# Sending 110 instead of 106 tokens through the row path of a mixture of single-neuron experts, with a shorter top-16 search

## The chip, the cores and the metric

The program runs on one core of a Trainium2 chip, as one launch. The metric is the device time of that launch in microseconds, the median of several executions. Times inside the program come from one profiled execution and count from the start of its span. TensorE, VectorE (DVE), ScalarE (ACT), GpSimd (POOL) and SyncE (SP) each run their own instruction list and meet on semaphores; 16 DMA engines move data, fed by queues of SP, ACT and POOL.

## The reference, cut to what matters

256 tokens of width 1024 pass through a first block (two kinds of attention, a gated merge and a product-key mixture of experts called PEER) and then a second block of two layers (mixers, cross attention and feed-forward nets). Everything is float32. The change lies in PEER:

```
q = (ht @ w_q).reshape(T, 8, 256)
s1 = einsum('thd,nd->thn', q[..., :128], sub_k1)      # 128 keys
s2 = einsum('thd,nd->thn', q[..., 128:], sub_k2)
v1, i1 = top_k(s1, 16);  v2, i2 = top_k(s2, 16)
cand = v1[..., :, None] + v2[..., None, :]            # 16 x 16 = 256 sums
vals, pos = top_k(cand, 16)
experts = i1 * 128 + i2 at pos                        # one of 16384
gates = softmax(vals)
a = einsum('cd,chkd->chk', x, expert_u[experts])
out = einsum('chk,chkd->cd', gelu(a) * gates, expert_v[experts])
```

So each token takes 8 x 16 = 128 experts out of 16384, and each expert is one row of `expert_u` and one row of `expert_v`, 1024 numbers each.

## The kernel before, in words

**Two ways through PEER.** The 256 tokens are split. The first DENSE = 150 tokens go the dense way: TensorE multiplies them with all 16384 rows of u, ScalarE applies GELU into `H`, VectorE multiplies H with gates that are zero for experts not chosen, and TensorE multiplies with all rows of v. The last SPARSE = 106 tokens go the row way: GpSimd fetches only the chosen rows by indirect DMA, 128 at a time (one for each partition), and VectorE does the arithmetic. A *dot* (`row_dots`, L1926) multiplies a fetched 128 x 1024 block of u rows with the tokens' inputs and sums along the row; an *add* (`row_adds`, L2047, the first of a set L2043) adds a block of v rows times a weight to a running sum.

**How rows are laid on partitions.** The last 64 tokens (SPARSE_A) have two partitions each and 64 pairs (of token and expert) a partition. The 42 tokens before them (SPARSE_B) have three partitions each, 126 of the 128, and 43 pairs a partition. So there are CHUNKS = 64 + 43 = 107 fetches of u rows and as many of v rows, into ROWS = 7 buffers (`fetched`). A fetch into a buffer waits until the operation seven places before it is done (`dot_ready`, `row_added`). The sums of the partitions of one token are put together at the end by a small matmul with a 0/1 matrix (`fold`, `fold_b`, L1051).

**The weight stream.** SP loads all large weights in slots of 128 x 2048 float32 (1.05 MB) into a ring of four, in the order of use. 64 slots of u and 64 of v are the expert stage. Each holds two blocks of 128 experts; a block is eight float32 matmuls, which stand in the trace as two records each, with DENSE moving columns: `up_block` L928 and `down_block` L936, 2048 records each.

**The order of the work.** TensorE: query projections, key scores, `sparse_rows` (turns the row tokens' inputs so that each partition holds its token's input), the transposed residual, keys and values of the second layer's cross attention (`k1`, `v1`, `k0b`), then the expert stage: 64 u blocks in a loop, 64 u blocks mixed with the gate matmuls of the first half (`mixed(0)`, L949), 64 v blocks with those of the second half (`mixed(1)`), 64 v blocks in a loop. Then `ab_pool`, `ab_v`, `ab_u` (L1019, L1030, L1038) for the first half of the tokens, the fold (L1051), and the same for the second half.

VectorE's list is written out by hand and interleaves three things: the routing (top 16 by MAX8, FIND_INDEX8 and MATCH_REPLACE8 in `best16`, the sums in `candidates` L1938, the index arithmetic in `pick`), the one-hots and gates for the dense tokens (`one_hots` L2080 to L2083, `apply_gates` L2090), and the dots and adds. The constants DOTS_* and TURNS_* say how many dots and adds go into each place. Tile 1 (tokens 128 to 255) is routed first, as its rows are needed: heads 0 to 3, a pick, the pairs to GpSimd (`stage_rows(0)`), then heads 4 to 7 with four dots each, a pick, `stage_rows(1)`. Tile 0 follows, all heads at once, with dots between the steps. By DOTS_FIRST = 70 dots the routing is done, and TensorE, which needs the one-hots from its 65th block on, waits for `e_ready`. After the second half of the gates come the remaining dots and all adds but the last LAST_ADDS = 14, then `residual(0, q)` (L2121), which TensorE's `ab_pool` waits for, then the last 14 adds, for which the fold waits.

GpSimd's list: the first pairs are copied from upper to lower partitions (`rows_of`, L2515), then 96 fetches of u, 64 of v, 11 of u, 43 of v; after fetch ROWS + DOTS_EARLY it takes the second half of the pairs, and after ROWS + DOTS_GATES four copies (L2546, L2548) that bring gates and the pairs of the 42 tokens.

ScalarE evicts the matmuls of the k1, v1 and k0b stages and applies the GELUs of the expert stage (L1437).

What paces the fetches is this wait of GpSimd's list, and its like for v:

```
if m >= ROWS:
    pool.wait_ge(dot_ready, m - ROWS + 1)
```

## Time and profile before

| | us |
|---|---|
| median of three runs (1749.55, 1750.46, 2243.38) | 1750.46 |
| the profiled execution's own time | 1749.03 |
| its span | 1747.2 |
| TensorE busy | 1719.6 (98%) |
| VectorE busy | 1108.3 (63%) |
| ScalarE busy | 240.8 (14%) |
| GpSimd busy | 308.2 (18%) |
| moved by DMA | 439.64 MB, mean 252 GB/s |
| the weight stream (SP's queue) | 305.15 MB |
| GpSimd's queue | 125.92 MB |
| TensorE's granted clock, mean | 0.997 of full speed |

Busy time is the time in which an engine works on something; TensorE's matmuls are pipelined, so its busy time also holds time in which the next weights are loaded. A row of the timeline has the start, the duration, engine, line, operation and tile, and in brackets the idle time before it with what ended that. "Landing" is the time from the issue of a DMA to the arrival of its last byte.

### The profile page before, as it was taken

The page shows a single profiled execution, that of the slowest core. Times are in us where ns is not written, and L with a number is a line of the kernel's source. Part 1 is how long each engine was busy: PE and PEld are TensorE (multiplying, and loading weights), DVE is VectorE, ACT ScalarE, POOL GpSimd, SP SyncE. Part 2 cuts the span into 40 slices and gives each one's busy share as a digit, 9 for nine tenths or more (in the row PEclk, how much of TensorE's full clock was granted, in tenths as well). Part 3 has the DMA queues.
Part 4 walks back from the last instruction along what each step waited for, and adds up shares of the span by engine and source line. Part 5 has one row for each costly group of instructions (what it writes and reads, how often), then busy time and mean ns, then how long its engine had stood idle before and what let it go on. Part 6 is the DMA issues. An engine that isn't in the chain of part 4 may idle for free.

```text
span 1747.2 us, 29460 instructions
## 1 busy us (share of the span) xinstructions
PE 1719.6 (98%) x11745; PEld 1470.1 (84%) x11745; DVE 1108.3 (63%) x2405; ACT 240.8 (14%) x600; POOL 308.2 (18%) x282
## 2 busy tenths in 40 slices
PE   8999999999999999999999999999999999999997
PEld 7887576987999999999999858699955978699943
DVE  5653534897656988899433542379974762379974
ACT  1016511111423111000000011011100001011100
POOL 0010000245333444444322200000000000000000
PEclk9999999999999999999999999999999999999999
DMA  7544242799999999999999745365454535355441
GB/s 280 192 149 159 71 150 101 249 330 386 413 417 415 414 412 395 403 414 415 416 417 417 289 203 192 118 217 169 169 172 166 169 128 191 115 171 169 170 172 67
DMA packets 76609, 439.64 MB, mean 252 GB/s; under 512 B 8566, under 2 KB 8656, under 8 KB 37840
## 3 DMA queue, kind: packets, MB, share of 16 engines
q1 hardware_dynamic: 42624, 305.15, 46.6%
q0 software_dynamic: 32592, 125.92, 18.5%
q10 hardware_dynamic: 1280, 6.96, 1.0%
q8 instruction: 82, 1.34, 0.3%
q14 instruction: 31, 0.25, 0.0%
HBM read 432.69 MB, written 5.24 MB: 251 GB/s over the span
## 4 chain that ended last, share of the span: by engine, by line
PE 82%; DMA 9%; DVE 7%; issue 1%; ACT 0%; POOL 0%; SPq 0%; DVEq 0%; POOLq 0%
PE ps L1150 16%; PE ps L936 14%; PE ps L543 10%; PE ps L589 9%; DMA arena<-u_rows,sparse_pairs 7%; PE ps L928 7%; PE ps L1188 4%; PE ps L628 3%; PE ps L501 3%; DVE arena L1926 2%; PE ps L789 2%; PE ps L838 2%; PE ps L802 2%; PE ps L949 1%; PE ps L1019 1%
## 5 line engine op out<-in xcount | busy, mean ns | idle before, releaser
L928 PE MATMUL ps<-xT,ring 128*128 128x150 f32 x2048 | 268.2, 294 | 0.0
L936 PE MATMUL ps<-arena,ring 128*128 128x150 f32 (+1 forms) x2048 | 266.3, 292 | 0.9 <-DMA ring<-stream 0.9
L928 PEld LDWEIGHTS ps<-xT,ring 128*128 128x128 f32 x2048 | 264.2, 191 | 0.1
L936 PEld LDWEIGHTS ps<-arena,ring 128*128 128x128 f32 x2048 | 262.2, 190 | 1.1 <-issue 1.1
L543 PE MATMUL ps<-ring,arena 128*128 128x512 f32 x416 | 181.4, 593 | 0.4 <-ACT arena L1501 0.4
L2047 DVE SCALAR_TENSOR_TENSOR arena<-arena,sparse_dots 128x1024 f32<-128x1024 f32 x105 | 134.7, 1283 | 72.1 <-DMA arena<-v_rows,sparse_pairs 66.8
L2522 POOL DMA_INDIRECT arena<-v_rows,sparse_pairs x107 | 132.5, 1239 | 221.7 <-DVE arena L2047 175.8
L1926 DVE CUSTOM_DVE_ANT_0 arena<-arena 128x1024 f32<-128x1024 f32 x107 | 128.1, 1223 | 67.6 <-DMA arena<-u_rows,sparse_pairs 67.1
L2485 POOL TENSOR_SCALAR stat<-stat 128x1 f32<-128x1 f32 (+2 forms) x23 | 4.4, 190 | 891.8 <-DVE stat L2221 694.8
L2522 POOL DMA_INDIRECT arena<-u_rows,sparse_pairs x107 | 130.3, 1218 | 168.6 <-DVE sparse_dots L1926 144.7
L543 PEld LDWEIGHTS ps<-ring,arena 128*128 128x128 f32 x416 | 78.1, 190 | 92.8 <-issue 92.2
L589 PEld LDWEIGHTS ps<-xT,ring 128*128 128x128 f32 x1344 | 152.2, 192 | 3.0 <-issue 2.9
L589 PE MATMUL ps<-xT,ring 128*128 128x128 f32 x1344 | 153.2, 275 | 0.0
L1150 PE MATMUL ps<-arena 128*128 128x128 f32 x1128 | 133.7, 275 | 0.0
L1150 PEld LDWEIGHTS ps<-arena 128*128 128x128 f32 x1128 | 129.8, 192 | 0.0
L1150 PE MATMUL ps<-xT,ring 128*128 128x128 f32 x752 | 91.7, 275 | 0.0
L1150 PEld LDWEIGHTS ps<-xT,ring 128*128 128x128 f32 x752 | 87.8, 192 | 0.0
L501 PE MATMUL ps<-xT,ring 128*128 128x256 f32 x288 | 63.1, 380 | 0.0
L1437 ACT ACTIVATE arena<-ps 128x150 f32 x128 | 37.9, 296 | 172.7 <-PE ps L928 172.5
L501 PEld LDWEIGHTS ps<-xT,ring 128*128 128x128 f32 x288 | 54.5, 190 | 7.1
L1188 PE MATMUL ps<-arena 128*128 128x512 f32 x112 | 52.9, 594 | 0.3
L1775 DVE CUSTOM_DVE_ANT_0 arena<-ps,small 128x128 f32<-128x128 f32 (+1 forms) x48 | 14.6, 355 | 59.2 <-PE ps L719 35.3
(341 smaller groups left out, 2214.4 us busy)
## 6 DMA issues: line engine op xcount, KB each, us to landing
ring<-stream SPq DMA_DIRECT2D x288, 1024.0 KB, 7.7
arena<-second_params POOLq DMA_DIRECT2D x6, 1024.0 KB, 5.4
arena<-kv_scratch POOLq DMA_DIRECT2D x2, 2048.0 KB, 13.8
kv_scratch<-arena ACTq DMA_DIRECT2D x2, 1024.0 KB, 10.9
arena<-held_params ACTq DMA_DIRECT2D x1, 2048.0 KB, 16.7
arena<-u_rows,sparse_pairs POOLq DMA_INDIRECT x107, 15.2
arena<-v_rows,sparse_pairs POOLq DMA_INDIRECT x107, 12.5
arena<-second_params POOLq DMA_DIRECT2D x1, 1536.0 KB, 6.3
```

The lines of the kernel that those rows point to most:

```text
L501: ins = pe.matmul(ps[:, bank, t * T:(t + 1) * T], w[:, k * 2 * P + t * P:k * 2 * P + (t + 1) * P], act[:, k, :], start=(k == 0), stop=(k = ...
L543: ins = pe.matmul(ps[:, bank0 + 2 * o + hf, :], act_of(2 * s + k, i), held[s][:, k * D + hf * 512:k * D + (hf + 1) * 512], start=(bank0 + ...
L589: ins = pe.matmul(ps[:, bank, t * T + i * P:t * T + (i + 1) * P], held[s][:, k * 2 * P + t * P:k * 2 * P + (t + 1) * P], xT[:, k, i * P:(i ...
L628: ins = pe.matmul(ps[:, b0 + b, half * T:(half + 1) * T], x[:, k, :], weight[:, k, :], start=(k == 0), stop=(k == 3))
L928: ins = pe.matmul(ps[:, o % 2, 0:DENSE], w[:, (o % 2) * D + k * P:(o % 2) * D + (k + 1) * P], xT[:, k, 0:DENSE], start=(k == 0), stop=(k = ...
L936: ins = pe.matmul(ps[:, 4 + k // 2, c:c + DENSE], w[:, (o % 2) * D + k * P:(o % 2) * D + (k + 1) * P], H[:, n, :], start=first and k % 2 = ...
L1150: ins = pe.matmul(ps[:, bank + b, c * P:(c + 1) * P], weight[:, k, :], x[:, k, :], start=(k == 0), stop=(k == 3))
L1188: return pe.matmul(ps[:, bank, :], x, weight, start=(m == 0), stop=(m == FT_PAIRS - 1 and bank < 4))
L1437: act.activation(H[:, n, :], ps[:, b, 0:DENSE], ACT.Gelu_apprx_tanh).then_inc(expert_gelu, 1)
L1926: dve.tensor_tensor_reduce(fetched[:, b, :], fetched[:, b, :], x_sparse[:, m // PAIRS_HALF, :], 1.0, 0.0, ALU.mult, ALU.add, dots[:, 0, m: ...
L2047: dve.scalar_tensor_tensor(total, fetched[:, b, :], dots[:, 0, m:m + 1], total, ALU.mult, ALU.add).then_inc(row_added, 1)
L2522: pool.indirect_dma_start(fetched[:, b, :], None, table, bass.IndirectOffsetOnAxis(ap=pairs[:, 0, m:m + 1].bitcast(U32), axis=0), bounds_c ...
```

## The change: what it does

Three things.

1. Four more tokens (SPARSE_C) take the row way; DENSE is 146. They are tokens 146 to 149. Each has 32 partitions and four pairs a partition (PAIRS_C), so that their pairs fill four more fetches of u and four of v: CHUNKS = 111. Their inputs are laid out by a ScalarE copy, eight TensorE transposes after `v1` and two ScalarE evictions, their running sum uses the third block of `x_sparse`, their pairs come by eight small copies on GpSimd's queue, and the fold gets eight more matmuls of four columns (16 records).
2. The second-level top 16 searches 112 sums instead of 256: rows 0 to 3 of the 16 x 16 table whole (64 sums), rows 4 to 15 only their first four (48 sums). The 16 largest sums of two descending lists all lie among these. The position in the shorter table is turned into the two digits by other arithmetic in `pick`.
3. Five dots (DOTS_KEYS) stand ahead of head 4 of tile 1. The other places of dots and adds move up by three (DOTS_FIRST 73, DOTS_TURN 77, TURNS_UP 119, TURNS_DOWN 167).

```diff
 SPARSE_A = 64
 SPARSE_B = 42
-SETS_B = P // SPARSE_B
-SPARSE = SPARSE_A + SPARSE_B
+SPARSE_C = 4
+SETS_B, SETS_C = P // SPARSE_B, P // SPARSE_C
+SPARSE = SPARSE_A + SPARSE_B + SPARSE_C
...
-CHUNKS = PAIRS_HALF + PAIRS_B
+FIRST_C = PAIRS_HALF + PAIRS_B
+PAIRS_C = P // SETS_C
+CHUNKS = FIRST_C + PAIRS_C
 PH_LATE = 4
 DOTS_HEAD = 4
-DOTS_EARLY = DOTS_HEAD * PH_LATE
+DOTS_KEYS = 5
+DOTS_EARLY = DOTS_KEYS + DOTS_HEAD * PH_LATE
...
-DOTS_FIRST = 70
-DOTS_TURN = 74
-TURNS_UP = 116
-TURNS_DOWN = 164
+DOTS_FIRST = 73
+DOTS_TURN = 77
+TURNS_UP = 119
+TURNS_DOWN = 167
...
+WIDE_A = 4
+WIDE = WIDE_A * TOPK
+NARROW_B = 4
+CAND = WIDE + (TOPK - WIDE_A) * NARROW_B
...  (TensorE, after v1)
+            pe.wait_ge(x_last_wide, 1)
+            pe.wait_ge(xres_T_ready, 4)
+            for k in range(KT):
+                ins = pe.transpose(ps[:, 2 + k // 4, (k % 4) * P:(k % 4 + 1) * P], x_wide_c[:, k], ident)
+            ins.then_inc(x_last_psum, 1)
...  (TensorE, the fold)
-                for part, (name, n) in enumerate((("fold", SPARSE_A), ("fold_b", SPARSE_B))):
-                    c = (k % 2) * T + (T - SPARSE_A, DENSE)[part]
-                    ins = pe.matmul(ps[:, 4 + k // 2, c:c + n], sparse_sum[:, part, k * P:(k + 1) * P], sm(name),
+                for part, (name, n) in enumerate((("fold", SPARSE_A), ("fold_b", SPARSE_B), ("fold_last", SPARSE_C))):
+                    c = (k % 2) * T + (T - SPARSE_A, DENSE + SPARSE_C, DENSE)[part]
+                    ins = pe.matmul(ps[:, 4 + k // 2, c:c + n], row_sums[part][:, k * P:(k + 1) * P], sm(name),
...  (ScalarE, between k1 and v1, and after v1)
+            act.wait_ge(x_sparse_ready, 1)
+            act.copy(x_wide_c.rearrange("p k (t e) -> p k t e", e=SETS_C),
+                     xT[:, :, DENSE:DENSE + SPARSE_C].unsqueeze(3).to_broadcast([P, KT, SPARSE_C, SETS_C]))\
+                .then_inc(x_last_wide, 1)
...
+            act.wait_ge(x_last_psum, 1)
+            for q in range(2):
+                ins = act.copy(x_sparse[:, 2, q * 512:(q + 1) * 512], ps[:, 2 + q, :])
+            ins.then_inc(x_last_ready, 1)
...  (VectorE, candidates)
-                    ins = dve.tensor_tensor(c4[:, h], tv[:, h, 0, :].unsqueeze(2).to_broadcast([P, TOPK, TOPK]),
-                                            tv[:, h, 1, :].unsqueeze(1).to_broadcast([P, TOPK, TOPK]), ALU.add)
+                    for a0, na, nb, c0 in ((0, WIDE_A, TOPK, 0), (WIDE_A, TOPK - WIDE_A, NARROW_B, WIDE)):
+                        ins = dve.tensor_tensor(cand[:, h, c0:c0 + na * nb].rearrange("p (a b) -> p a b", a=na),
+                                                tv[:, h, 0, a0:a0 + na].unsqueeze(2).to_broadcast([P, na, nb]),
+                                                tv[:, h, 1, 0:nb].unsqueeze(1).to_broadcast([P, na, nb]), ALU.add)
...  (VectorE, pick)
                     if n == 0:
-                        link(dve.tensor_single_scalar(du[:, hs], pu[:, hs], 4, ALU.logical_shift_right))
+                        dve.tensor_single_scalar(du[:, hs], pu[:, hs], 4, ALU.logical_shift_right)
+                        link(dve.tensor_single_scalar(dv[:, hs], pu[:, hs], 2, ALU.logical_shift_right))
+                        link(dve.scalar_tensor_tensor(d16, dv[:, hs].rearrange("p h k -> p k h"),
+                                                      float(WIDE_A - WIDE // NARROW_B),
+                                                      du[:, hs].rearrange("p h k -> p k h"), ALU.add, ALU.max))
                     else:
-                        link(dve.tensor_single_scalar(du[:, hs], pu[:, hs], 15, ALU.bitwise_and))
-                    link(dve.tensor_copy(d16, du[:, hs].rearrange("p h k -> p k h")))
+                        link(dve.tensor_single_scalar(dv[:, hs], pu[:, hs], 6, ALU.logical_shift_right))
+                        link(dve.tensor_scalar(dv[:, hs], dv[:, hs], float(NARROW_B - TOPK), float(TOPK - 1),
+                                               ALU.mult, ALU.add))
+                        link(dve.tensor_tensor(du[:, hs], pu[:, hs], dv[:, hs], ALU.bitwise_and))
+                        link(dve.tensor_copy(d16, du[:, hs].rearrange("p h k -> p k h")))
...  (VectorE, heads of tile 1)
             for h in range(PH):
+                if h == 4:
+                    row_dots(DOTS_KEYS)
...  (GpSimd, after the copies of the 42 tokens' pairs)
+                    for t in range(SPARSE_C):
+                        for n in range(2):
+                            pool.dma_start(pairs[SETS_C * t:SETS_C * (t + 1), n, FIRST_C:],
+                                           pairs_out_b[c_first + t:c_first + t + 1, n, 0:P]
+                                           .rearrange("o (e m) -> o e m", e=SETS_C)).then_inc(pairs_in, 16)
```

The rest renames buffers, adds the eight copies to every wait for `pairs_in`, and makes the arena one block of 1024 words larger at its end.

## Rows read from the trace of the kernel before

**Rows 1.** The page: DMA engines' busy tenths and rate in 40 equal slices.

```profile
DMA  7544242799999999999999745365454535355441
GB/s 280 192 149 159 71 150 101 249 330 386 413 417 415 414 412 395 403 414 415 416 417 417 289 203 192 118 217 169 169 172 166 169 128 191 115 171 169 170 172 67
```

**Rows 2.** Waits of VectorE, 400 to 572 us (total, times, longest us).

```profile
DVE arena L1926 <- DMA arena<-u_rows,sparse_pairs: 55.6, 34, 2.9
```

**Rows 3.** Row fetches issued 425 to 460 us: time to landing.

```profile
DMA to landing us min/median/max: 16.9/21.0/23.2
```

**Rows 4.** Timeline of TensorE, 535 to 600 us.

```profile
539.62 1.04 PE L968 MATMUL ps<-small,arena 128*128 128x128 f32 x8
...
559.54 8.41 PE L928 MATMUL ps<-xT,ring 128*128 128x150 f32 x64
571.63 0.64 PE L949 MATMUL ps<-e 128*128 128x64 f16 x16 [3.68 <-DVE e L2083]
```

**Rows 5.** Timeline of VectorE, 880 to 1040 us.

```profile
960.53 1.28 DVE L2047 SCALAR_TENSOR_TENSOR arena<-arena,sparse_dots 128x1024 f32<-128x1024 f32 x1 [1.86 <-DMA arena<-v_rows,sparse_pairs]
976.35 1.42 DVE L2121 TENSOR_TENSOR xT<-ps,arena 128x256 f32<-128x256 f32 x4 [14.53 <-PE ps L936]
977.68 19.33 DVE L2047 SCALAR_TENSOR_TENSOR arena<-arena,sparse_dots 128x1024 f32<-128x1024 f32 x14
```

**Rows 6.** The chain that ended last (start us, us, what).

```profile
88.86 34.62 PE ps L501 x160
...
836.27 65.41 PE ps L936 x512
...
976.92 7.38 PE ps L1019 x64
...
998.04 3.50 PE ps L1051 x32
...
1153.52 112.57 PE ps L1150 x1008
```

**Rows 7.** Busy time by windows: PE, PEld, DVE, ACT, POOL, clock, DMA share, GB/s.

```profile
320.00:360.00 40.00, 40.00 (x235) 36.15 (x231) 32.89 (x121) 8.97 (x17) 15.19 (x14) 1.00 0.76 275
360.00:400.00 40.00, 40.00 (x150) 28.35 (x149) 38.53 (x134) 3.72 (x7) 16.92 (x15) 1.00 0.89 319
...
640.00:680.00 40.00, 40.00 (x375) 39.85 (x374) 35.86 (x35) 5.56 (x19) 18.30 (x13) 1.00 0.99 397
680.00:720.00 40.00, 40.00 (x372) 39.85 (x371) 32.10 (x33) 3.32 (x12) 15.51 (x12) 1.00 1.00 397
...
920.00:960.00 40.00, 40.00 (x316) 40.00 (x315) 14.13 (x11) 0.00 (x0) 10.54 (x11) 1.00 1.02 416
```

**Rows 8.** Timeline of GpSimd's DMA issues.

```profile
331.09 1.15 POOL L2522 DMA_INDIRECT arena<-u_rows,sparse_pairs  x1 [2.04 <-DMA sparse_pairs<-arena]
...
449.93 1.93 POOL L2548 DMA_DIRECT2D sparse_pairs<-arena  x3
...
962.61 1.00 POOL L2522 DMA_INDIRECT arena<-v_rows,sparse_pairs  x1 [2.13 <-DVE arena L2047]
```

**Rows 9.** Timeline of VectorE, routing of tile 1, 315 to 345 us.

```profile
314.81 0.49 DVE L1898 MAX8 arena<-arena 128x8 f32<-128x128 f32 x2
...
318.28 0.43 DVE L1898 MAX8 arena<-arena 128x8 f32<-128x256 f32 x1
...
321.16 0.20 DVE L1952 TENSOR_SCALAR arena<-arena 128x64 uint32<-128x64 uint32 x1
...
338.95 0.49 DVE L1898 MAX8 arena<-arena 128x8 f32<-128x128 f32 x2 [5.46 <-ACT arena L1375]
```

**Rows 10.** Row fetches issued 960 to 1000 us: time to landing.

```profile
DMA to landing us min/median/max: 5.7/6.0/21.1
```

**Rows 11.** Waits: of VectorE, 572 to 838 us; of TensorE, 425 to 1010 us.

```profile
DVE arena L1926 <- DMA arena<-u_rows,sparse_pairs: 0.6, 1, 0.6
...
PE ps L936 <- DMA ring<-stream: 0.9, 1, 0.9
```

47 lines of the change are left out of this document (28 added, 19 removed).

## The prediction

> **What bounds the kernel now.** I read the page's slices first, then the chain of waits, the busy table by windows, and the timelines of VectorE, GpSimd and TensorE. TensorE is busy in nearly every slice, so the first reading is "TensorE sets the time". The DMA row beside it says something else: from the 11th to the 22nd slice (437 to 961 us) the engines are busy all the time at 395 to 417 GB/s [rows 1]. That is the expert stage (425 to 977 us): 128 stream slots of 1.05 MB, and the row fetches (214 of 128 x 1024 x 4 B = 0.524 MB). Two rates share one pipe. TensorE takes one slot in 32 matmul records of 0.1278 us and some gate work, about 4.3 us, or 243 GB/s; the row fetches live on the other 173 GB/s, one row in 3.0 us. The DVE rows confirm this: before 572 us VectorE waits 34 times and 55.6 us for rows [rows 2]. A fetch lands 21 us after its issue when all seven buffers are outstanding, 7 x 3.0 us [rows 3]. So TensorE is just ahead of a full DMA system, and the change asks TensorE to go faster and the DMA system to carry more.
>
> There are two places where rows hold TensorE. At 568 us it waits 3.7 us for VectorE's one-hots, which stand behind six row dots [rows 4]. At 976.35 us VectorE hands over the first residual; it was 14.5 us early there, since the add before it was at 960.53 [rows 5]. After that, 14 adds of 1.38 us end at 997.0, and the fold starts at 998.04, when TensorE has done its own 21 us of ab work [rows 5, 6]: both ends lie within 1 us.
>
> **Part 1, four columns fewer.** 4096 records lose four columns. From 150 to 256 columns a record goes from 0.1278 (65.41/512) to 0.2164 us (34.62/160), 0.84 ns a column; from 128 to 150 it is 0.73 ns (112.57/1008 = 0.1117) [rows 6]. So 13.7 us, at least 12.0. That is what TensorE alone would give. Gate matmuls fall from 600 to 584 records, 0.6 us. ScalarE's GELUs shrink by nothing that is waited for.
>
> **Part 2, eight more fetches.** Four more u rows and four more v rows: 8 x 0.524 = 4.19 MB, 10.1 us at 416 GB/s. VectorE gets 8 more operations of 1.2 to 1.3 us; it is idle 25 us of 40 at 920 to 960 us [rows 7], so they are hidden there. The four column turns cost an eight-transpose group on TensorE, 1.0 us by the nearest one [rows 4], before the expert stage; TensorE is early at 568 us, so the wait there takes it up. ScalarE's copy (1024 elements a partition) and two evictions of 512 go beside a ScalarE that is busy 14% of the span. The eight small pair copies on GpSimd cost 0.64 us each (1.93/3) [rows 8], 5.2 us on its queue at about 450 us. Behind them stand the next row fetches, but those wait anyway for VectorE's next dot, which comes after its candidate adds and maxima; bounds 0 and 2 us, I take 0.
>
> **Part 3, shorter routing.** Each second-level top 16 reads 112 numbers instead of 256. MAX8 over 256 takes 0.43 us, two over 128 take 0.49, about 0.28 for a first one [rows 9]; five passes save 0.75 us, and the two candidate adds about 0.1. Four heads save 3.4 us. The index arithmetic of one pick adds three small operations of 0.2 us [rows 9] and keeps one fewer cast: +0.6. The first pairs are ready 2.8 us earlier, the first fetch issues at 328.3 instead of 331.09 us [rows 8]. The same saving for tile 0 (6 us) falls where VectorE waits for rows, and is worth nothing by itself.
>
> **Part 4, five dots ahead of head 4.** VectorE idles 5.46 us there for the key scores until 338.95 [rows 9]. Nearest row for landing: the unloaded 5.7 to 6.0 us [rows 10]; the other end is the loaded 21 us [rows 3]. In 320 to 360 us the DMA engines move 275 GB/s [rows 7], so I take the low end plus seven rows through the pipe: the fifth row lands near 341.5, the dot ends at 342.7. Head 4 starts 3.7 us later than before, four heads give back 3.4, the pick takes 0.6: at 390 us VectorE is 1 us behind, but has 21 dots done instead of 16. The lead is 5 rows less half a row: 4.5. It is real only because DMA had room there: 275 and 319 GB/s in the two windows from 320 to 400 us, against 386 and 413 in the 10th and 11th slices [rows 1, 7].
>
> **The sum, in bytes.** From 400 us on only bytes count, since both needs share 416 GB/s. Before, the fetch issued at 962.61 (the 207th) lands 21.1 us later at 983.7 [rows 8, 10], those before it 3.1 to 3.8 us apart, so 204 rows have landed at 976.35. After, the residual stands behind 208 adds. Against 976.35: four rows more, +5.0 us; lead of 4.5 rows, -5.7; DMA room between 640 and 720 us, where it moved 397 instead of 416 GB/s, is 1.5 MB, -3.7 [rows 7]; the last ring slots are asked for in the same time, between 0 and +2.5 (one slot), I take 0.5, since the ring is four deep; the last add behind its row, +1.3. Sum -2.6. TensorE, which would come at about 965, waits there some 8 us. The rest follows: 14 adds of 1.38 (bound by VectorE, not by rows: at 1.26 us a row the pipe is a little faster), fold start 998.04 - 2.6 = 995.4. The fold grows from 32 to 48 records of 0.109 us (3.50/32) [rows 6]: +1.75, on the path. Net -0.85 us, called 0.8 below. Of 13.7 us on TensorE less than one is left.
>
> The Trainium skill, "DMA: Bandwidth & Descriptors", section "Where 436 GB/s comes from", gives 435 GB/s as the ceiling of the 16 ports. By that, eight fetches would cost 9.6 us, and the pipe would have room that my sum denies; the trace stays at 395 to 417 GB/s over those twelve slices, below that rule.
>
> Against its own execution: span 1747.2 - 0.8 = 1746.4; 1.83 us lie around it, so 1748.2. The median shown is 1.4 above the profiled time, the lowest run 0.5; I add 1.3: **1749.5 us**.
>
> **Rivals.**
> *TensorE sets the end after all.* The rows keep up, because the pipe was not full but only as full as was asked. For it: TensorE lost 0.9 us to a late slot in the whole stage, and VectorE waited only 0.6 us for rows between 572 and 838 us [rows 11]. Against: seven fetches outstanding and a landing time of 21 us [rows 3] at both ends of the stage. It gives -13.7 + 1.0 + 1.75 = -11, so 1739.3 with the wait at 568 kept and 1735.6 without it. The 435 GB/s above would lead here, through 19 GB/s more for 560 us, 20 rows; the trace so far bears that out nowhere. Chance 0.18, together with cases half way.
> *Slower: the five dots wait too long.* Place: VectorE ahead of head 4. If fetches there land with the median of the loaded stage, 15 us, the fifth (issued near 334) lands at 349 and head 4 starts 11 us late. All routing after it, the gates and the second half of the pairs shift by 8 us, GpSimd has no row to fetch meanwhile, and the DMA room at 380 to 400 us is lost: of the lead of 5.7 us nothing remains, and the wait at 568 grows. Price 6 to 8 us: 1755 to 1757. It decides from a fifth landing later than about 343.5 us, where the gain of 0.8 is gone. Chance 0.22.
> *Same mechanism as forecast*, 1744.5 to 1754 by its bounds (12.0 for TensorE changes nothing; 0 or 2.5 for the slots; 0 to 2 for the pair copies; lead 3 to 6 rows, 2 us each way): 0.56. The rest, 0.04, is a change that shifts code or buffers and meets something not in the trace.
>
> **The numbers.** The range takes in the forecast and both neighbours up to what leaves 0.2 out: 1739 to 1757. A measurement of this kernel can tell 2%, 35 us, from no change. The largest gain worked out is 15 us, the largest loss 8, so within 2%: 0.97; faster 0.01, slower 0.02 for the unforeseen.
>
> **What would show it.** The expert matmuls at 0.1244 to 0.1249 us a record show part 1. Five VectorE dots ending near 342.7 us, and head 4 right behind, show part 4; an end past 345 speaks for the slower rival. DMA at 416 GB/s from 400 to 990 us, landing times of 20 us, and a TensorE wait of 5 to 10 us on the first residual (L1019) show the sum; without that wait, and the fold at 985, the first rival holds. If VectorE has row waits between 700 and 836 us and the gate matmuls wait for one-hots, the loss comes earlier than I put it. The sum is wrong if the DMA rate in the stage exceeds 420 GB/s, or if rows lead by less than 3 at 400 us.

## The result, and the profile after

The change makes the kernel slower: 1759.68 us (median of five runs, 1758.01 to 1760.91) against 1750.52 us for the kernel before, a ratio of 1.0054 with a 95% interval of 1.0043 to 1.0065. The forecast was 1749.5 us in a range up to 1757. The profiled execution took 1759.46 us, its span 1757.7 us, 10.5 us more than before. The mean granted TensorE clock is 0.990, before it was 0.997.

The first view is again the page: TensorE's busy tenths and its clock, and the DMA rows.

```profile
PE   8999999999999999999999699999999999999997
...
PEclk9999999999999999999999899999999999999998
DMA  7534243799999999999999645365444535344451
GB/s 278 191 141 153 73 152 106 271 372 384 404 418 410 416 416 412 416 416 416 416 418 417 257 204 170 119 235 172 169 168 166 170 120 191 119 170 168 168 173 67
```

One slice, the 23rd (967 to 1011 us), is no longer full: TensorE waits there, at a lower clock. The DMA row carries 384 GB/s and more from the 10th slice on, and is at 416 nearly to the end of the stage; before, it sagged to 395 and 403 in two slices [rows 1]. The waits of TensorE (425 to 1010 us: total, times, longest) say where:

```profile
PE ps L1040 <- DVE xT L2162: 13.5, 1, 13.5
PE ps L989 <- DVE arena L2062: 3.7, 1, 3.7
PE ps L970 <- DVE e L2124: 1.3, 2, 0.9
PE ps L957 <- DMA ring<-stream: 1.1, 1, 1.1
```

L1040 is the ab_pool stage (L1019 before), L2162 the residual (L2121 before), L989 the transposes of the routing result. The 3.7 us for the one-hots behind six dots [rows 4] are gone, and 3.7 us for the end of the routing stand in their place, 27 us earlier, again with a low clock behind them: the next 144 records took 20.03 us, 18.46 where no wait stood ahead of them (columns_only below). The 13.5 us are new. The timeline of TensorE (start, us, what, idle time before it):

```profile
981.37 9.75 PE L1040 MATMUL ps<-xT,ring 128*128 128x128 f32 x64 [13.49 <-DVE xT L2162]
...
1004.69 5.42 PE L1072 MATMUL ps<-small,arena 128*128 128x64 f32 x48
1009.97 9.02 PE L1040 MATMUL ps<-xT,ring 128*128 128x128 f32 x64
```

The same 64 records took 7.38 us before [rows 6], here 9.75 and, behind the fold, 9.02. In the kernel before, those behind the fold were at full speed too (timeline of TensorE, before):

```profile
1001.37 7.39 PE L1019 MATMUL ps<-xT,ring 128*128 128x128 f32 x64
```

TensorE has no wait between 981.37 and the fold: its own work sets the fold's start, and VectorE's last add is over at 1000.7, 4 us ahead. The windows give the reason (busy time of PE, PEld, DVE, ACT, POOL, then granted clock, DMA share, GB/s):

```profile
965.00:970.00 5.00, 2.89 (x24) 2.67 (x22) 1.88 (x2) 0.00 (x0) 1.00 (x1) 1.00 1.02 417
970.00:975.00 5.00, 0.00 (x0) 0.00 (x0) 1.37 (x2) 0.00 (x0) 2.00 (x2) 0.77 1.02 419
975.00:980.00 5.00, 0.00 (x0) 0.00 (x0) 4.17 (x4) 0.00 (x0) 2.70 (x2) 0.50 0.89 338
980.00:985.00 5.00, 3.63 (x17) 3.66 (x18) 4.79 (x8) 0.00 (x0) 3.26 (x4) 0.50 0.96 356
...
1005.00:1010.00 5.00, 5.00 (x48) 5.00 (x46) 1.27 (x3) 0.00 (x0) 0.00 (x0) 1.00 0.00 0
1010.00:1015.00 5.00, 5.00 (x31) 5.00 (x32) 0.48 (x2) 0.00 (x0) 1.67 (x3) 0.66 0.55 187
```

In the wait the clock falls to 0.50, that is to 1.2 from 2.4 GHz, and is still there when the next stage begins; it falls a second time behind the fold. The Trainium skill, "TensorE: Matmul & The Clock Gate", section "What's actually happening", says that the throttled state is the default and activity releases it; for the first of these dips the trace agrees, TensorE had done nothing since 967.88.

On VectorE (timeline, 956 to 985 us) one sees what the residual waits for:

```profile
956.83 1.28 DVE L2088 SCALAR_TENSOR_TENSOR arena<-arena,sparse_dots 128x1024 f32<-128x1024 f32 x1 [2.48 <-DMA arena<-v_rows,sparse_pairs]
...
968.07 1.28 DVE L2088 SCALAR_TENSOR_TENSOR arena<-arena,sparse_dots 128x1024 f32<-128x1024 f32 x1 [2.47 <-DMA arena<-v_rows,sparse_pairs]
971.79 1.29 DVE L2088 SCALAR_TENSOR_TENSOR arena<-arena,sparse_dots 128x1024 f32<-128x1024 f32 x1 [2.45 <-DMA arena<-v_rows,sparse_pairs]
974.92 1.28 DVE L2088 SCALAR_TENSOR_TENSOR arena<-arena,sparse_dots 128x1024 f32<-128x1024 f32 x1 [1.84 <-DMA arena<-v_rows,sparse_pairs]
976.83 4.06 DVE L2088 SCALAR_TENSOR_TENSOR arena<-arena,sparse_dots 128x1024 f32<-128x1024 f32 x3 [0.62 <-DMA arena<-v_rows,sparse_pairs]
980.81 1.41 DVE L2162 TENSOR_TENSOR xT<-ps,arena 128x256 f32<-128x256 f32 x4
```

Before, VectorE was idle for 14.5 us ahead of the residual and TensorE set it [rows 5]. Now one row lands about every 3.75 us (971.79 less 968.07 is such a step) until the stream has nothing more to load, and the residual stands right behind an add. VectorE is idle for 1.8 to 2.5 us ahead of these adds, so it is the landing of the rows that it waits for, not its own work. The two engines have changed places. In the chain that ended last the DMA engines have 18%.

### The profile page after: what moved, and what is told of

The parts are those of the page before. It is cut to its first block, busy times and chain, and to the rows that moved or that the text cites. A ratio compares the mean times of both kernels' runs of the same rounds, so it can differ in the third digit from the quotient of the medians.

```text
span 1757.7 us, 29545 instructions
## 1 busy us (share of the span) xinstructions
PE 1715.2 (98%) x11753; PEld 1463.9 (83%) x11753; DVE 1105.2 (63%) x2442; ACT 242.5 (14%) x603; POOL 320.5 (18%) x298
## 3 DMA queue, kind: packets, MB, share of 16 engines
q1 hardware_dynamic: 42624, 305.15, 46.2%
q0 software_dynamic: 34000, 130.12, 18.9%
## 4 chain that ended last, share of the span: by engine, by line
PE 69%; DMA 18%; DVE 8%; issue 4%; POOL 0%; ACT 0%; SPq 0%; DVEq 0%; POOLq 0%
PE ps L1171 16%; PE ps L559 10%; DMA arena<-v_rows,sparse_pairs 9%; PE ps L949 8%; DMA arena<-u_rows,sparse_pairs 8%; PE ps L605 7%; PE ps L1209 4%; PE ps L644 3%; PE ps L957 3%; PE ps L517 2%; DVE arena L1955 2%; PE ps L805 2%; PE ps L854 2%; PE ps L818 2%; PE ps L1040 1%
## 5 line engine op out<-in xcount | busy, mean ns | idle before, releaser
L949 PE MATMUL ps<-xT,ring 128*128 128x146 f32 x2048 | 262.2, 290 | 0.0
L957 PE MATMUL ps<-arena,ring 128*128 128x146 f32 (+1 forms) x2048 | 259.5, 288 | 1.1 <-DMA ring<-stream 1.1
L957 PEld LDWEIGHTS ps<-arena,ring 128*128 128x128 f32 x2048 | 255.5, 190 | 1.3 <-issue 1.3
L2088 DVE SCALAR_TENSOR_TENSOR arena<-arena,sparse_dots 128x1024 f32<-128x1024 f32 x108 | 138.6, 1283 | 86.3 <-DMA arena<-v_rows,sparse_pairs 81.7
L1955 DVE CUSTOM_DVE_ANT_0 arena<-arena 128x1024 f32<-128x1024 f32 x111 | 132.8, 1223 | 78.5 <-DMA arena<-u_rows,sparse_pairs 78.0
L2563 POOL DMA_INDIRECT arena<-u_rows,sparse_pairs x111 | 135.6, 1221 | 168.3 <-DVE sparse_dots L1955 131.4
L1466 ACT ACTIVATE arena<-ps 128x146 f32 x128 | 37.4, 293 | 162.3 <-PE ps L949 162.1
## 6 DMA issues: line engine op xcount, KB each, us to landing
arena<-kv_scratch POOLq DMA_DIRECT2D x2, 2048.0 KB, 13.1
kv_scratch<-arena ACTq DMA_DIRECT2D x2, 1024.0 KB, 10.5
```

What stands on the lines that cost most here:

```text
L949: ins = pe.matmul(ps[:, o % 2, 0:DENSE], w[:, (o % 2) * D + k * P:(o % 2) * D + (k + 1) * P], xT[:, k, 0:DENSE], start=(k == 0), stop=(k = ...
L957: ins = pe.matmul(ps[:, 4 + k // 2, c:c + DENSE], w[:, (o % 2) * D + k * P:(o % 2) * D + (k + 1) * P], H[:, n, :], start=first and k % 2 = ...
L1466: act.activation(H[:, n, :], ps[:, b, 0:DENSE], ACT.Gelu_apprx_tanh).then_inc(expert_gelu, 1)
L1955: dve.tensor_tensor_reduce(fetched[:, b, :], fetched[:, b, :], x_sparse[:, set_of(m), :], 1.0, 0.0, ALU.mult, ALU.add, dots[:, 0, m:m + 1] ...
L2088: dve.scalar_tensor_tensor(total, fetched[:, b, :], dots[:, 0, m:m + 1], total, ALU.mult, ALU.add).then_inc(row_added, 1)
L2563: pool.indirect_dma_start(fetched[:, b, :], None, table, bass.IndirectOffsetOnAxis(ap=pairs[:, 0, m:m + 1].bitcast(U32), axis=0), bounds_c ...
```

## The experiments

Fourteen kernels ran. Each was timed beside the kernel before on its own chip; the medians of the kernel before were 1750.0 to 1750.7 us each time, so the medians can be compared, with some 2 us of doubt (the runs of one kernel scatter by 3 to 15 us). The waits are those of TensorE in each profile between 244 and 1020 us.

| kernel | us | ratio to before, 95% | waits of TensorE |
|---|---|---|---|
| the change | 1759.7 | 1.0043 to 1.0065 | 13.5 residual, 3.7 routing |
| nofetch | 1748.1 | 0.9978 to 1.0002 | 3.7 routing, 0.6 residual |
| wide150 | 1759.8 | 1.0048 to 1.0087 | 6.8 residual |
| ab_late | 1760.0 | 1.0040 to 1.0074 | 13.1 ring, 2.5 routing |
| last18 | 1759.9 | 1.0042 to 1.0076 | 8.8 residual, 6.8 ScalarE, 2.2 last add |
| nofold | 1757.7 | 1.0028 to 1.0067 | 14.4 residual, 3.3 routing |
| warm | 1758.4 | 1.0034 to 1.0075 | 6.5 ScalarE (the rest is filled) |
| c2 | 1755.0 | 1.0011 to 1.0042 | 5.9 ScalarE, 2.8 residual |
| routing_106 | 1746.3 | 0.9968 to 0.9987 | 0.6 residual |
| columns_only | 1743.1 | 0.9939 to 0.9972 | 3.4 ScalarE, 0.6 residual |
| routing_no_dots | 1746.8 | 0.9963 to 0.9985 | 1.4 one-hots, 0.6 residual |
| old_routing | 1766.5 | 1.0067 to 1.0106 | 14.3 residual, 5.7 one-hots, 4.2 routing |
| fold_early | 1756.5 | 1.0019 to 1.0045 | 13.8 ScalarE, 12.9 residual |
| fold_early_fill | 1758.5 | 1.0035 to 1.0078 | 4.7 residual, 3.3 routing |
| fold_early_2 | 1748.7 | 0.9980 to 1.0006 | 3.2 routing, 1.7 last add |

**What the eight fetches cost: nofetch.**

```diff
-CHUNKS = FIRST_C + PAIRS_C
+CHUNKS = FIRST_C
+PAIR_COLS = FIRST_C + PAIRS_C          # width of the pairs tile only
```

> The changed kernel without the eight fetches of the four new tokens (their eight dots and adds go with them; the fold then sums their copied x, so their part of the output is left out). What stays of the change: four columns less for TensorE, the shorter routing, the eight small pair copies, the eight transposes, the third fold. Theory B (bytes: the residual add waits for the last rows, and the eight fetches, 4.2 MB at 0.417 MB/us = 10.1 us, are what makes them late; the 13.5 us of waiting then lower TensorE's clock): residual at about 971, TensorE waits about 3 us at L1040, its first 64 matmuls take 7.4 us again; time 1759.7 - 10.1 - 2.4 = 1747.2, range 1745 to 1749.5. Rival C (what TensorE itself was given, transposes, third fold and the early low clock, is the loss): 1757 to 1760, nothing back. Rival O (the order on GpSimd and VectorE: pair copies that hold up the fetches, quotas of dots): at least half of the loss stays, 1754 or more.

1748.09 us, 11.6 less than the change: the eight fetches are the loss, rival C is out, and so is O. (The profiled execution, 1743.51, was the fastest of its ten.) The residual starts at 965.67, behind an idle time of 9.2 us, so TensorE sets it again; I had expected it at about 971, set by rows. The last add ahead of it ended at 956.45, 24 us earlier than in the change, though eight fetches are 10.1 us of bytes: while the stream has work, VectorE's next row is 3.75 us away and not the 1.26 us of its bytes alone, as the stream's bytes pass in between. But the gain of four columns did not appear in full either. Timeline of TensorE:

```profile
966.24 7.38 PE L1041 MATMUL ps<-xT,ring 128*128 128x128 f32 x64 [0.61 <-DVE xT L2163]
...
987.66 6.13 PE L1073 MATMUL ps<-small,arena 128*128 128x64 f32 x48 [0.30 <-DVE arena L2089]
993.65 10.04 PE L1041 MATMUL ps<-xT,ring 128*128 128x128 f32 x64
```

The fold and the 64 records behind it took 6.13 + 10.04 us, where the kernel before has 3.50 and 7.39.

**What the four columns earn: wide150.**

```diff
-ps[:, o % 2, 0:DENSE], ... xT[:, k, 0:DENSE]           # up_block
+ps[:, o % 2, 0:DENSE + 4], ... xT[:, k, 0:DENSE + 4]
-ps[:, 4 + k // 2, c:c + DENSE], ... H[:, n, :]         # down_block
+ps[:, 4 + k // 2, c:c + DENSE + 4], ... xT[:, k, 0:DENSE + 4]
```

> The changed kernel with TensorE's 2,048 expert matmuls at 150 columns again, as before the change (the four extra columns are computed and not used; the down matmuls read x in place of H, so the output is not the reference's, the instructions and waits are). Theory B: TensorE reaches the end of the stage at 967.9 + 7.9 = 975.8, takes about two ring slots less (2.1 MB, up to 5 us of transfers) ahead of the last rows, so the residual comes at 976 to 979 and not at 980.8; TensorE waits 0 to 3 us, keeps its clock; time 1759.7 - 2 to 5 - 2.4 = 1752.5 to 1755.5: four columns more cost less than nothing. Rival C (TensorE's own work sets the end): 1759.7 + 7.9 = 1767.6. Rival O (order, quotas): residual unchanged at 980.8, time 1757 to 1760.

1759.77 us, the same as the change. TensorE arrives 6.7 us later and the end does not move: its wait at the residual is 6.8 and not 13.5 us. (Its expert matmuls do some 12 to 13 us more, and not the 7.9 of my expectation: a record of the v blocks takes 0.0032 us longer, one of the u blocks 0.002 to 0.0034, over 4096 records. Some of that is regained, as TensorE comes late enough not to wait at 541 us.) TensorE first, then VectorE's ninth add ahead of the residual:

```profile
981.35 9.95 PE L1040 MATMUL ps<-xT,ring 128*128 128x128 f32 x64 [6.82 <-DVE xT L2162]
```

```profile
952.22 1.28 DVE L2088 SCALAR_TENSOR_TENSOR arena<-arena,sparse_dots 128x1024 f32<-128x1024 f32 x1 [2.49 <-DMA arena<-v_rows,sparse_pairs]
```

Rival C (1767.6) falls; the residual starts at 980.78, as the third expectation (O) had it, and theory B's 976 to 979 missed. The same add ran at 956.83 in the change, so the rows of wide150 were 4.6 us ahead there and lost it again: SP issued the stream's last slot before the residual at 975.0 us, and at 968.4 in the change, and the DMA engines still moved 411 to 413 GB/s at 975 to 985 us, where the change had fallen to 338 and 356. So a slower TensorE moved the stream's bytes to a later time and did not bring the residual forward. Why both residuals fall within 0.03 us of each other these profiles do not show. The clock fell behind a wait of 6.8 us as it did behind one of 13.5.

**Are the ring's last slots in the rows' way: ab_late.**

```diff
+                        if first_slot + q == START["ab_pool"]:
+                            sp.wait_ge(row_added, CHUNKS - LAST_ADDS)
                         sp.wait_ge(slot_done, first_slot + q - RING + 1)
```

> The changed kernel with one wait more: SP asks for the two ab_pool slots of the ring, and what follows them, only when the adds that stand ahead of the residual are done, so that none of those bytes is moved ahead of the last rows. Theory B (the ring's last four slots, 4.2 MB, share the queues with the last rows; I had priced this at 0.5 us): residual up to 10 us earlier, at 971 to 976, but the first ab_pool slot is then asked for only there and lands 3 to 5 us later; net residual-to-TensorE start at 976 to 980; time 1755 to 1759. Rival O (the rows are late by their own order, not by shared bytes): residual stays at 980 to 981 and the slots come on top, time 1762 to 1766.

1760.01 us. The mechanism is there: with the ring held back the residual comes at 975.57, 5.2 us earlier than in the change. Timeline of VectorE:

```profile
962.91 1.28 DVE L2095 SCALAR_TENSOR_TENSOR arena<-arena,sparse_dots 128x1024 f32<-128x1024 f32 x1 [2.49 <-DMA arena<-v_rows,sparse_pairs]
964.50 1.28 DVE L2095 SCALAR_TENSOR_TENSOR arena<-arena,sparse_dots 128x1024 f32<-128x1024 f32 x1 [0.30 <-DMA arena<-v_rows,sparse_pairs]
966.04 9.61 DVE L2095 SCALAR_TENSOR_TENSOR arena<-arena,sparse_dots 128x1024 f32<-128x1024 f32 x7 [0.26 <-DMA arena<-v_rows,sparse_pairs]
975.57 1.41 DVE L2169 TENSOR_TENSOR xT<-ps,arena 128x256 f32<-128x256 f32 x4
```

Up to 962.91 one row in 3.77 us; then the next is there after 1.59 us, and the seven after it go at VectorE's own pace. The two profiles should be compared from the same add on. The ninth ahead of the residual is the one at 962.91 here and at 956.83 in the change: this execution was 6.1 us behind (its expert stage began 3.8 us later), and took 12.7 us from there to the residual where the change took 24.0. So the ring's four slots stand for 11.3 us in this place, near the 10.1 us of their bytes. But the first ab_pool slot lands only at 983.9 (wait `PE ps L1047 <- DMA ring<-stream`, 13.1 us), as the last rows now compete with it. The time is not regained, and no run shows an order of these bytes in which it would be. The Trainium skill, "DMA: Bandwidth & Descriptors", section "Queues, rings and completion order", says that an engine goes round the queues it has work for, a packet of each in turn; the page of the profile has 305.15 MB in 42624 packets for the ring's queue and 130.12 MB in 34000 for the rows', that is 7.2 against 3.8 KB a packet, which gives the rows 0.35 of what is moved (an estimate by that rule); a row in 3.75 us is 140 GB/s, 0.34 of 417: the trace agrees.

**Fewer adds ahead of the residual: last18.**

```diff
-LAST_ADDS = 14
+LAST_ADDS = 18
```

> The changed kernel with LAST_ADDS = 18 in place of 14: four adds more go behind the first half of the residual. Theory B: the residual follows the add that ran at 971.79, so it starts at 973.1 and not 980.8; TensorE waits 5 us, not 13.5; the 18 adds end at about 999.5 and the fold starts at 999.8, not 1004.7; the clock falls less: time 1759.7 - 4.9 - 1 to 2 = 1752.5 to 1754.5. Rival C (the loss lies in TensorE's clock and fold, whatever the wait): 1757 or more. Rival O (the rows after the residual are what counts): adds wait for rows behind the residual and the fold starts at 1003 or later, 1758 or more.

1759.88 us: no gain, the forecast of 5 us was wrong. In this run the rows were two behind those of the change, at 970 us and already at 914, the residual came at 979.20 and not at 973.1, and the fold waited 2.2 us for the last add, at 1004.7. What is taken out ahead of the residual stands behind it. Why the rows were two behind is not explained by the edit; TensorE had an additional early wait of 6.8 us for ScalarE in this profile.

**The third fold and the clock: nofold.**

```diff
-(("fold", SPARSE_A), ("fold_b", SPARSE_B), ("fold_last", SPARSE_C))
+(("fold", SPARSE_A), ("fold_b", SPARSE_B))
```

> The changed kernel without the third fold's eight matmuls (16 records); the row sums of the four new tokens are made and not added, so their part of the output is left out. The page of the changed kernel has the fold at 5.42 us, the 64 matmuls behind it at 9.02 us and a granted clock of 0.66 at 1010 to 1015; before they were 3.50 and about 7.3 us at full clock. Theory F (the thin third fold itself takes 1.8 us and lowers the clock for what follows): fold 3.5, the next 64 matmuls 7.4, no low clock at 1005 to 1020, time 1759.7 - 1.9 - 1.7 = 1756.1. Rival W (that low clock is an after-effect of the 13.5 us for which TensorE waited at 968): fold 3.5, the 64 matmuls still 9.0, time 1757.8.

1757.69 us by the median, 1754.92 for the profiled execution, within a scatter of 1754.7 to 1762.1; the median alone cannot choose. The timeline can:

```profile
979.92 10.07 PE L1040 MATMUL ps<-xT,ring 128*128 128x128 f32 x64 [14.44 <-DVE xT L2162]
...
1003.57 3.66 PE L1072 MATMUL ps<-small,arena 128*128 128x64 f32 x32
1007.06 7.39 PE L1040 MATMUL ps<-xT,ring 128*128 128x128 f32 x64
```

The wait of 14.4 us is as in the change, yet behind 32 records instead of 48 the next 64 take 7.39 us. So theory F: the second dip comes with the third fold (warm below is the exception).

**The clock in the wait: warm.**

```diff
+            for _ in range(14):
+                pe.matmul(ps[:, 3, :], ident, small[:, 0:512], start=True, stop=True)
             ab_pool(0)
```

> The changed kernel with 14 matmuls of 512 columns into a free PSUM bank, results unused, issued by TensorE between its last expert matmul and the wait for the residual: 14 x 0.88 = 12.3 us of work inside the 13.5 us of waiting. Theory W (the wait lowers the clock, and that costs): granted clock 0.95 or more at 970 to 990, the first 64 matmuls of the next stage 7.4 us and not 9.75, time 1759.7 - 2.4 = 1757.3; the dip behind the fold stays. Rival N (the clock at that place costs nothing at the end, as the last adds set the fold's start): 1759 to 1760.

1758.37 us. TensorE came only at 974.27 in this profile (it had waited 6.5 us for ScalarE near 525), so that the filling matmuls lasted until 986.28, 0.7 us past the residual at 985.57. So the wait was filled to its end: the clock stayed at 1.00 and both groups of 64 records took 7.3 to 7.4 us, the second one in spite of the 48 thin records ahead of it. What the clock is worth at the end this run does not tell.

**Half the tokens: c2.**

```diff
-SPARSE_C = 4
+SPARSE_C = 2        # and the quotas DOTS_FIRST, DOTS_TURN, TURNS_UP, TURNS_DOWN one lower
```

> The change with two new tokens in place of four (108 by rows, each of the two on 64 partitions with two pairs a partition; 148 columns for TensorE, four fetches). Theory B (bytes decide when the residual can start): 2.1 MB fewer, 5.0 us, so residual at 975.5 to 977; TensorE comes at 967.9 + 4 = 971.9 and waits 4 to 5 us; fold and what follows as in the changed kernel; time 1759.7 - 5.0 - 0 to 2 = 1752.7 to 1754.7. Rival C (the loss is the third fold, the transposes and the clock, not the bytes): 1757 to 1760. Rival S (the fewest columns win, TensorE sets the end): over 1761.

1754.96 us, 4.7 less than the change, just past the upper end of what theory B gave. The residual comes at 976.24, the fold at 999.39.

The fold and the 64 records behind it take 5.42 and 9.02 us, as in the change; what came back is half of the fetches.

**The shorter routing alone: routing_106.** The kernel before with the new `candidates`, `pick` and the five dots; 106 tokens.

> The kernel before with the shorter routing alone (candidates of 112 and not 256, the extra index arithmetic, five dots moved in front of the fifth head), 106 tokens as before. All theories that hold TensorE to set the end of the expert stage before the change (0.6 us of waiting at its end, rows done 14.5 us ahead): the residual does not move, 1750.0 within 0.7. Rival O (the five dots, which wait for the first rows, delay the pairs, the second part of the fetches and so the gates): 1752 or more. A gain below 1749 would need the routing to have set TensorE's wait for the gates at 571.

1746.27 us, 3.9 us faster than before by the ratio, and all my expectations missed but the last sentence. In its profile TensorE has no wait between 425 and 1010 us but 0.8 and 0.6 us:

```profile
PE ps L942 <- DMA ring<-stream: 0.8, 1, 0.8
PE ps L1025 <- DVE xT L2137: 0.6, 1, 0.6
```

The wait of 3.68 us [rows 4] is gone, and with it a low clock of the kernel before that I had not looked for. Windows of before, and then its timeline:

```profile
570.00:575.00 5.00, 3.37 (x29) 3.38 (x30) 4.34 (x6) 0.00 (x0) 1.48 (x2) 0.75 1.02 415
```

```profile
572.10 8.04 PE L928 MATMUL ps<-xT,ring 128*128 128x150 f32 x48
579.98 0.63 PE L949 MATMUL ps<-e 128*128 128x64 f16 x16
580.44 6.37 PE L928 MATMUL ps<-xT,ring 128*128 128x150 f32 x48
```

48 records of 6.37 us took 8.04 behind the wait. 3.68 + 1.67 = 5.35 us were to be had there, and 3.9 to 4.4 came.

**Which part of it: routing_no_dots.**

```diff
-                if h == 4:
-                    row_dots(DOTS_KEYS)
```

> The kernel before with the shorter routing and without the five dots ahead of the fifth head. routing_106 ran at 1746.3 (before 1750.7): its trace has no wait of 3.7 us for the one-hots behind six dots, no granted clock of 0.75 and 0.91 at 570 to 580, and 6.37 us where 48 matmuls took 8.04. Theory D (the lead in rows from the five dots removes that wait): without them the wait comes back, 1750 to 1751. Theory R (the shorter arithmetic for both tiles, 6 to 9 us less of VectorE ahead of the gates, removes it): as routing_106, 1745.5 to 1747.5.

1746.77 us: theory R. The arithmetic alone does it; a wait of 1.4 us is left, and the clock does not fall. The five dots add nothing measurable with 106 tokens.

**Columns without fetches and without the third fold: columns_only.** nofetch and nofold together.

> The changed kernel without the eight fetches and without the third fold (146 columns for TensorE, the shorter routing, the eight pair copies and the eight transposes stay; the four new tokens' part of the output is left out). With nofetch beside it this prices the third fold where TensorE does not wait ahead of it, with routing_106 it prices the four columns. Theory F (thin matmuls one after another lower the clock; in nofetch fold and the 64 matmuls behind it took 6.13 + 10.04 us, in routing_106 3.66 + 7.39): 5.1 us less than nofetch, so 1743.0, and 3.3 less than routing_106; not the full 7.9 us of the columns, since the transposes (0.9) and the pair copies stay. Rival W (the dip in nofetch has another cause): fold 3.7 but the 64 matmuls 9 us or more, time 1745 to 1747.

1743.06 us, as expected. 5.0 us less than nofetch, the price of the third fold where TensorE sets the end (timeline of TensorE; compare nofetch's 6.13 and 10.04):

```profile
992.01 3.77 PE L1073 MATMUL ps<-small,arena 128*128 128x64 f32 x32 [0.88 <-DVE arena L2089]
995.60 7.39 PE L1041 MATMUL ps<-xT,ring 128*128 128x128 f32 x64
```

3.2 us less than routing_106, of the 12 to 13 that TensorE's expert matmuls gain. The rest is found in the two profiles: the stage begins 1.5 us later (0.9 of it the transposes); 3.4 us go into a wait at 525 us (`PE ps L950 <- ACT arena L1467`) and 1.6 into slower records behind it (160 in 21.69 us); 1.8 into longer waits for one-hots and for the ring; 0.9 into the wait ahead of the fold. The wait at 525 us is one where ScalarE holds the next GELU behind the second set of gate exponentials, which need VectorE's routing, which waits for rows. TensorE arrives at that place sooner than VectorE can be ready.

**The old routing with 110 tokens: old_routing.**

```diff
-DOTS_KEYS = 5
+DOTS_KEYS = 0       # and candidates of 256, as before
```

> The changed kernel with the routing as before (candidates of 256, no five dots ahead of the fifth head); 110 tokens by rows and all quotas else as in the change. Theory B (the residual waits for the rows, so every row of lead counts; the change had 5 dots more done at 400 us): the lead of 4.5 to 5 rows falls, the residual comes 6 to 15 us later, at 987 to 996, and VectorE's gates make TensorE wait for 4 to 9 us near 545 to 575, which is hidden in the later wait; time 1766 to 1775. Rival K (the lead is given back before the end of the stage, as the two needs share one pipe): 1759 to 1762.

1766.54 us, 6.9 us more than the change. TensorE starts ab_pool at 989.15, 7.8 us later than in the change, and waits 5.7 us for one-hots on the way. In the change, where rows set the end, the routing was worth 7 us; the five dots and the arithmetic are not told apart in it.

**The third fold out of the way: fold_early.** The four new tokens' rows are summed ahead of the last set, and their fold stands before `ab_pool(0)`:

```diff
+            pe.wait_ge(row_added, B_AT)
+            for k in range(KT):
+                c = (k % 2) * T + DENSE
+                ins = pe.matmul(ps[:, 4 + k // 2, c:c + SPARSE_C], row_sums[2][:, k * P:(k + 1) * P], sm("fold_last"), ...)
+            ins.then_inc(x_last_psum, 1)
             ab_pool(0)
```

> The changed kernel with the four new tokens' rows summed ahead of the last set and not behind it, so that their fold (8 matmuls, 16 thin records) runs while TensorE waits for the residual and not between the two other folds and the next stage; same work, full output. Theory F: the fold on the path takes 3.5 us and not 5.4, no low clock behind it, the 64 matmuls 7.4 us and not 9.0; residual as before at 980 to 981, first 64 matmuls near 10 us; time 1759.7 - 1.9 - 1.7 = 1756.1. Rival (the order of the rows matters, or the clock falls there all the same): 1758.5 or more.

1756.48 us, 3.2 less than the change, as theory F has it, though its ten runs lie 10.8 us apart. The profiled execution was the slowest of its ten (1764.6): a wait of 13.8 us for ScalarE that ended at 532.6 us, residual at 989.62. Its fold is the expected one:

```profile
1013.28 3.66 PE L1079 MATMUL ps<-small,arena 128*128 128x64 f32 x32
1016.77 7.39 PE L1041 MATMUL ps<-xT,ring 128*128 128x128 f32 x64
```

**Filling the wait again: fold_early_fill.** fold_early with nine of the filling matmuls behind the early fold.

> fold_early (1756.5 us) with nine matmuls of 512 columns, results unused, behind its early third fold: 9 x 0.87 = 7.8 us of work in a wait of about 12. In the run with 14 of them TensorE came late and they outlasted the wait, so the end said nothing. Theory W (the low clock in the wait costs the 2 to 2.7 us by which the first 64 matmuls are longer than 7.4): they take 7.4 to 8.2 us, time 1756.5 - 2 = 1754.5. Rival N (another limit, such as the last adds, takes the gain up): 1756 or more. In either case the rest of the loss, 4 us or more over the kernel before, stays, if it is the bytes ahead of the residual.

1758.53 us, not faster. The nine matmuls ended at 978.3, TensorE was idle for 4.69 us, and the first 64 records took 10.26 us at a clock of 0.72 and 0.59. A short idle time was enough, so the run does not show what a full clock would give. That stays open.

**The same with two tokens: fold_early_2.**

> fold_early with two new tokens in place of four (108 by rows, 148 columns, four fetches). Theory B and F together: c2 (1755.0) less the 1.9 + 1.7 us that the fold and the clock behind it gave back with four tokens: 1751.4, range 1750 to 1753; so still not under the 1746.3 of the shorter routing with 106 tokens, since four rows cost the residual more than the two columns give. Rival (rows still have room for two tokens, only the fold stood against them): 1746 or less.

1748.70 us (twelve runs), under my 1750 to 1753 and over the rival's 1746: no difference from the kernel before that can be measured, and 2.4 us behind routing_106 by the medians (the two intervals touch). The residual comes at 971.75 without a wait for rows worth the name; what is left is a wait of 1.7 us ahead of the fold, and a dip behind it:

```profile
995.12 4.70 PE L1079 MATMUL ps<-small,arena 128*128 128x64 f32 x32 [1.69 <-DVE arena L2097]
999.61 9.75 PE L1041 MATMUL ps<-xT,ring 128*128 128x128 f32 x64
```

So in this profile a thin fold of 32 records behind 1.7 us of idle time did what 48 do. Of the kernels that compute all of the output, routing_106 and routing_no_dots (1746.3 and 1746.8) are the fastest, ahead of both kernels of this case.

## Why the prediction was wrong, point by point

**The reading of the bound was right, and its consequence drawn too small.** TensorE just ahead of a full DMA system, a new wait at the first residual, hardly anything left of the columns: all of it came (wide150). The waiting was 13.5 us, not 8, and the end moved by +10.5 in place of -0.8.

**Part 1 held.** The v blocks run at 79.75/640 = 0.1246 us a record, inside 0.1244 to 0.1249. Over 4096 records that is some 12 to 13 us, near the 13.7 forecast. TensorE reached the end of the stage at 967.88, 8.4 us sooner than before, and not at 965: the stage began 3.0 us later, and the wait that stood at 568 us only moved, with the low clock behind it (3.7 + 1.6 us from 541 us on).

**Part 4 held as a step.** The first, second and fifth of the five dots and the head behind them, on VectorE's timeline, 330 to 346 us:

```profile
335.23 1.23 DVE L1955 CUSTOM_DVE_ANT_0 arena<-arena 128x1024 f32<-128x1024 f32 x1 [2.27 <-DMA arena<-u_rows,sparse_pairs]
338.91 1.29 DVE L1955 CUSTOM_DVE_ANT_0 arena<-arena 128x1024 f32<-128x1024 f32 x1 [2.45 <-DMA arena<-u_rows,sparse_pairs]
...
342.75 1.23 DVE L1955 CUSTOM_DVE_ANT_0 arena<-arena 128x1024 f32<-128x1024 f32 x1
343.90 0.48 DVE L1927 MAX8 arena<-arena 128x8 f32<-128x128 f32 x2
```

The dots end at 343.98, forecast 342.7, and head 4 follows at once. The fifth landing was before 342.75, under the 343.5 from which the slower rival was to decide: that rival was not what happened. The lead was 5 operations at 400 us (26 against 21), forecast 4.5. The first fetch came at 330.50 and not 328.3, mostly since this execution was 2.1 us behind from 244 us on.

**The sum in bytes failed by 7.1 us.** It put the residual at 973.75; VectorE did it at 980.81. I add up the bytes that passed from 325 us to the residual in both traces (rate times stretch): some 4.4 MB more passed than before (good to 0.3 MB, since the rates are whole GB/s), and of that some 2.1 to 2.6 are rows. Term by term:
- *The last ring slots*, taken at 0.5 with 2.5 as the bound: about two more slots, 2.0 MB or 4.8 us, had passed ahead of the residual. This is what the rows leave of the 4.4 MB, no count of its own. With TensorE 8.4 us earlier and the residual not earlier, the ring fills up for the next stage in between. The bound itself was wrong: "since the ring is four deep" speaks for up to four slots, not for one. ab_late shows 11.3 us for holding all four back, counted from the same add. Mis-sized by 4.3.
- *The lead and the start of the stage.* The lead was 5 rows, 4.5 forecast. But the stage began at 428.2 us and not 425.2, which was not in the sum: 0.9 of it are the transposes, which I had let the wait at 568 take up, and it takes up TensorE's delay but not that of the bytes. The other 2.1 are the 2.1 us above: a granted clock of 0.86 and 0.80 at 85 to 95 us (1.7 us), behind 32 matmuls of 24 columns that are the same in both kernels, and a wait of 0.4 for the stream at 134. Nine of the sixteen profiles of this study have that dip, with the change or without, so it is no effect of the change; the median of the runs holds it or not by chance. Lead and start meet in the stretch from 325 to 439 us: 358 GB/s against 341 before, 1.9 MB or 4.7 us gained where the sum had 5.7 for the lead. Mis-sized by 1.0.
- *The rates.* Between 439 and 573 us the engines moved 411 GB/s and in the last 13 us 381, where the sum had 416: together 2.7 us.
- *The room* was found: 414 GB/s at 640 to 720 us, 397 before.

These come to 8.0 us for 7.1, as near as rates in whole GB/s allow; the split is an estimate, and the slots are the largest term in it.

**The clock was missing as a term.** From the residual to the fold there were 21.7 us in my sum, 23.9 in the trace, for the 64 records at 9.75 us; behind the fold another 1.63 us. The fold itself was sized right (1.75 forecast, 1.92 found). 7.1 + 2.2 + 0.2 + 1.6 = 11.1 of the 11.3 us by which the span was missed. That it is TensorE's wait that brings the first dip is shown by warm, where the filled wait left the clock at 1.00 and the records at 7.31 us; that this would give 2.2 us back at the end is not shown, by warm or by fold_early_fill.

**Part 3 missed its second effect.** "The same saving for tile 0 (6 us) falls where VectorE waits for rows, and is worth nothing by itself" is wrong for the kernel before: routing_no_dots is 4 us faster. I had the row for it: in the kernel before TensorE set the end, so 3.68 us of waiting [rows 4] were on the path, and their cause was VectorE's late one-hots. With the columns gone the same 4 us are hidden in the wait for the residual. I never asked what each part would give without the other.

**The eight transposes "absorbed by the wait at 568".** The wait was not there any more: it moved to 541 us, where TensorE asks for the routing result, or, in other profiles with fewer columns, to between 519 and 533 us, where ScalarE waits for the gates; 3 to 14 us. In the change it lies ahead of a longer wait. In columns_only it is on the path.

**One sign of the sum being late was there.** The prediction named row waits between 700 and 836 us and one-hots that are waited for. VectorE waited 10.4 us for rows in that stretch, where before it had not waited for any, and TensorE 1.3 us for one-hots from 425 us to the residual.

**GpSimd's eight copies** took 3.97 us at 452.69, 0.50 each where I had 0.64, and their price of 0 cannot be told from small ones: columns_only keeps them and lands where it should.

## What to carry to other kernels

When a faster engine and more transfers meet on one full DMA system, add up all bytes that can pass ahead of the instruction that waits, and count the prefetch of the following stage at its full depth if the waiting instruction comes later than the engine that frees its buffers. Price every part of a change alone as well: here the arithmetic alone gives 4 us, the tokens take 13, and the sum hides both. A wait on TensorE can cost more than its length (1.6 to 2.9 us more behind the waits of 2.8 to 14.4 us here), so read the granted clock and the time of the same records behind it before calling the wait absorbed.

## What the runs showed of the hardware that I had not expected

- Thin matmuls are followed by a low clock, not always. Behind 48 fold records the next 64 took 9.0 to 10.0 us in the change, nofetch, wide150, ab_late, last18, old_routing and c2, and 7.39 in warm, where the filling matmuls had kept TensorE busy up to the stage. That this spared it is not shown: in nofetch TensorE had been idle for only 0.6 and 0.3 us, at a full clock, and the dip came all the same. Behind 32 they took 7.4 in nofold, routing_106, routing_no_dots, columns_only, fold_early and fold_early_fill, but 9.75 in fold_early_2, with 1.7 us idle ahead of the fold.
- From 920 us on, while the ring's queue had work, a row of 0.524 MB came about every 3.75 us (3.1 at the least) whether TensorE took 150 or 146 columns; with the ring held back it came in 1.6 us or less.
- The same kernel's rows can be two or more fetches ahead or behind at the same point of another execution, and with them the end: ten runs of fold_early lay between 1753.9 and 1764.6 us, ten of routing_106, where rows set nothing, between 1743.1 and 1748.8.
